# First FFN of a diffusion-transformer layer: VectorE's order of work at the end of each round

## What was changed

In every round but the last, the two splits due after the last unit and that unit's modulation rows are no longer made ahead of the adds. The splits are made behind adds 2 and 5 (counted from 0), the modulation rows behind adds 9 and 15. Which splits and rows a round makes stays the same.

```diff
                 for u in range(units - (g == LAST)):
                     whole(g, u)
                     low(g, u)
+                    if u == units - 1:
+                        continue
                     for j in due(u):
                         split_lo(dve, PIECES * g + j)
                     for m in products(units * g + u) if g < LAST else ():
                         modulate(m)
                 if g < LAST:
+
+                    splits, rows = due(units - 1), products(units * (g + 1) - 1)
                     for y in range(ys):
                         add(g, y)
+                        if y in (2, 5):
+                            split_lo(dve, PIECES * g + splits[(y - 2) // 3])
+                        if y in (9, 15) and (y - 9) // 6 < len(rows):
+                            modulate(rows[(y - 9) // 6])
```

## The computation

```python
def modulated_norm(x, g, mod, i):
    return rmsnorm(x, g) * (1 + mod[i + 1]) + mod[i]

def swiglu(h, wg, wu, wd):
    return (jax.nn.silu(h @ wg) * (h @ wu)) @ wd

# inside the layer; D_MODEL = 1024, D_FF = 2816
mod_x = (jax.nn.silu(c) @ w_ada[l] + b_ada[l]).reshape(B, N_MOD, D_MODEL)...
mod_c = (jax.nn.silu(c_ctx) @ w_ada[l] + b_ada[l]).reshape(N_MOD, D_MODEL)
x = x + 0.5 * mod_x[2] * swiglu(modulated_norm(x, norm_ffn1[l], mod_x, 0), ffn1_wg[l], ffn1_wu[l], ffn1_wd[l])
xc = xc + 0.5 * mod_c[2] * swiglu(modulated_norm(xc, norm_ffn1[l], mod_c, 0), ffn1_wg[l], ffn1_wu[l], ffn1_wd[l])
px = modulated_norm(x, norm_mix[l], mod_x, 3) @ w_in[l]
...
```

## The kernel as it stood

| what | value |
|---|---|
| time, median of three runs | 2100.52 us |
| time of the profiled execution | 2098.28 us |
| span of its slowest core (core 7) | 2096.5 us |
| spans of all cores | 2080.6 to 2096.5 us |
| PE busy on that core | 1827.3 us, 87% |
| VectorE (DVE) busy | 1099.3 us, 52% |
| ScalarE (ACT) busy | 613.5 us, 29% |
| mean granted clock of TensorE, cores 0 to 7 | 0.943 to 0.933 |

### Its profile

One profiled execution on the slowest core, in us unless ns is written; L12 is line 12 of the kernel. 1 busy time (PEld: TensorE's weight loads), 2 busy tenths in 40 slices (PEclk: granted clock), 3 DMA queues, 4 the chain that ended last, 5 costly groups with the idle time before them and its releaser, 6 DMA issues. The chain is left out here.

```text
span 2096.5 us, 27284 instructions; the slowest of 8 cores (2080.6 to 2096.5 us)
## 1 busy us (share of the span) xinstructions
PE 1827.3 (87%) x11433; PEld 1522.3 (73%) x11433; DVE 1099.3 (52%) x1886; ACT 613.5 (29%) x953; POOL 94.3 (4%) x108
## 2 busy tenths in 40 slices
PE   4999999999999999999998889978338888886798
PEld 1588888787887888888787668876127777774576
DVE  4753434434444344453840226665875666636787
ACT  3521121110211102112431321125434444423575
POOL 0310000000000000000000000000002121100100
PEclk8999999999999999999999989998659999958899
DMA  8431121311222113211111230221000102004895
GB/s 283 133 121 59 62 81 54 107 63 69 91 76 95 62 70 96 76 61 41 41 51 41 60 111 21 80 85 58 0 0 2 48 35 82 7 1 137 314 298 194
DMA packets 60601, 176.38 MB, mean 84 GB/s; under 512 B 6176, under 2 KB 12096, under 8 KB 58048
## 3 DMA queue, kind: packets, MB, share of 16 engines
q1 hardware_dynamic: 60480, 174.64, 25.0%
HBM read 169.09 MB, written 5.54 MB: 83 GB/s over the span
## 5 line engine op out<-in xcount | busy, mean ns | idle before, releaser
L170 PE MATMUL ffn_ps<-h_lo,ffn_w_hi 128*128 128x512 f32 (+1 forms) x1184 | 418.9, 354 | 3.1 <-DVE ffn_w_lo L617 3.1
L171 PE MATMUL ffn_ps<-h_hi,ffn_w_lo 128*128 128x512 f32 (+1 forms) x1184 | 418.0, 353 | 0.0
L172 PE MATMUL ffn_ps<-h_hi,ffn_w_hi 128*128 128x512 f32 (+1 forms) x1184 | 417.6, 353 | 0.0
L170 PEld LDWEIGHTS ffn_ps<-h_lo,ffn_w_hi 128*128 128x128 f32 x1184 | 224.9, 190 | 34.2 <-DVE ffn_w_lo L617 3.4
L172 PEld LDWEIGHTS ffn_ps<-h_hi,ffn_w_hi 128*128 128x128 f32 x1184 | 224.6, 190 | 30.6
L171 PEld LDWEIGHTS ffn_ps<-h_hi,ffn_w_lo 128*128 128x128 f32 x1184 | 224.8, 190 | 30.3 <-issue 0.2
L747 DVE TENSOR_TENSOR ffn_a_whole<-ffn_a_whole,ffn_ps 128x512 f32<-128x512 f32 (+1 forms) x66 | 39.5, 599 | 351.2 <-PE ffn_ps L172 350.0
L760 DVE SCALAR_TENSOR_TENSOR first<-ffn_ps,gate,first 128x512 f32<-128x512 f32 (+1 forms) x264 | 170.6, 659 | 88.7 <-PE ffn_ps L172 88.6
L170 PE MATMUL ffn_ps<-ffn_a_lo,ffn_w_hi 128*128 128x512 f32 (+1 forms) x528 | 190.0, 360 | 20.9 <-DVE first L760 20.7
L171 PE MATMUL ffn_ps<-ffn_a_hi,ffn_w_lo 128*128 128x512 f32 (+1 forms) x528 | 189.0, 358 | 0.0
L172 PE MATMUL ffn_ps<-ffn_a_hi,ffn_w_hi 128*128 128x512 f32 (+1 forms) x528 | 188.8, 358 | 0.0
(11 more groups left out here) (398 smaller groups left out, 3185.0 us busy)
## 6 DMA issues: line engine op xcount, KB each, us to landing
ffn_raw<-in_w_ffn_dram SPq DMA_DIRECT2D x66, 512.0 KB, 4.9
ffn_squares<-in_w_ada_late_dram SPq DMA_DIRECT2D x32, 512.0 KB, 4.2
row<-in_w_ada_late_dram SPq DMA_DIRECT2D x32, 512.0 KB, 3.9
ada_ada_w<-in_w_ada_dram SPq DMA_DIRECT2D x6, 2048.0 KB, 18.4
projection_raw<-in_w_rw_dram SPq DMA_DIRECT2D x15, 512.0 KB, 5.1
first<-in_w_gu_dram SPq DMA_DIRECT2D x6, 1024.0 KB, 14.6
beta<-in_w_gu_dram SPq DMA_DIRECT2D x6, 1024.0 KB, 14.4
alpha<-in_w_gu_dram SPq DMA_DIRECT2D x5, 1024.0 KB, 10.4
```

The lines of the kernel that those rows point to most:

```text
L170: pe.matmul(out, whi, alo, start=start, stop=False)
L171: pe.matmul(out, wlo, ahi, start=False, stop=False)
L172: return pe.matmul(out, whi, ahi, start=False, stop=stop)
```

## Expected

TensorE was taken to set the time in the first FFN's rounds, its gaps ended by VectorE's first adds. 2100.5 less 20.7 of stops and 5 of clock gives 2075 us, range 2067 to 2086.

## On the chip

The edit saved 1.3% of the run time.

The changed kernel takes 2072.32 us (median of four runs, 2063.82 to 2080.01), the kernel before 2101.09 us (median with the runs beside it). The ratio is 0.9873, with a 95% interval of 0.9844 to 0.9902: about 27 us, or 1.3%, faster.

What follows compares the result with a forecast made beforehand.

Steps and rivals of the forecast that it cites:

- the 20.7 us that TensorE waited for the first adds: First FFN rounds, one core: TensorE's ten stops for VectorE's first adds, 20.7 us in all, counted as wholly gained.
- 5 us on the granted clock: Rounds with a long stop, clock 0.98: if stops cause it, some three rounds regain 1.7 us each, about 5 us.
- a split or a row between the adds would be absorbed: Between a round's adds: each delays the next add at most 1.3 us, made good over two or three adds; no stop.
- nothing to be given back at the next round's start: Next round's start: the moved splits are due only then, about 25 us later, so no time is lost there.
- Its strongest way to a slower kernel: The 830 us of rounds: clock about 0.95 without pauses, costing about 40 us, ending near 2120 us; chance of slower 0.03.

## Afterwards

### Why the prediction was right

The main cause is shown. In the kernel before, VectorE made two weight splits and up to two modulation rows at a round's end before it added the first down product, and TensorE, which has four banks for these products, stood still in nine rounds (and once more, for 0.4 us, in the last round, which the change leaves alone); the first down product to the last took 883 us on average over the cores, and 855.3 us with the adds first. Those 28 us, about 22 of stops and about 6 of lowered clock behind them, account for the measured gain (2101.09 to 2072.32 us, ratio 0.9873, about 27 us).

- The prediction took the 20.7 us that TensorE waited for the first adds as fully regained. Nine of the ten stops went, 20.3 us; the tenth, 0.4 us, is in the last round and stayed. The profile's wait times are a little short, as they count from the modelled end of a matmul, 0.39 us behind its start, while matmuls follow each other every 0.23 us: 0.16 us at each of nine stops, 1.5 us in all. And the first matmul behind each stop is followed by the next after 0.34 us instead of 0.23 us, 1.0 us in all.
- It put 5 us on the granted clock, on the reading that rounds with a mean clock of 0.98 instead of 1.00 had paid for their long stops. The finer windows show that each such round holds a stretch of about 3.4 us at half clock, which costs about 1.6 us (matmuls of 512 columns start 0.43 us apart there instead of 0.23 us); core 7 had three of them, the other cores three to six. On core 7 the sum is 20.3 + 1.5 + 1.0 + 4.9 = 27.7 us against the 28.0 us measured. That the stop brings it on, and not the weight loads that go out together behind it, is shown: stops made by idle sums on VectorE, with a DMA share of 0.00, lowered the clock in the same way, and bunched loads without a stop did not.
- It said that a split or a row between the adds would be absorbed. It was: VectorE's idle time before the next add fell from 0.61 to 0.18 us and was 0.61 again one add later, and TensorE was busy for all of each round (82.7 of 82.7 us). Even both splits behind the third add and both rows behind the sixth stopped nothing.
- It expected nothing to be given back at the next round's start. Nothing was: from one round's last add to the next one's it is 82.6 us in the nine rounds that follow the first, on every core.
- Its strongest way to a slower kernel was that TensorE without pauses would be granted less clock, 0.95 on average. The ten rounds ran at 1.00 on all eight cores of the execution that has a trace. The other three have none; single cores had a mean clock down to 0.927 over the whole program there, against 0.939 to 0.949 in the traced one, and in which part is not known. The median gained even so.
- Where it was thin: it treated splits and rows as one block that costs its length. With the rows alone moved, the down products took 859.4 and 860.7 us on the two cores with an undisturbed clock; with the splits alone moved, 855.3 to 855.5 us on all, the whole gain. So there are about 3.3 us of slack (three products of 1.36 us less an add of 0.75 us) by which the first add may start late before the fifth product has to wait for its bank, and only what goes beyond it costs: where the first add came 6.0 us behind VectorE's last low part, TensorE stood for 2.7 us. And it didn't see that the longest stops on core 7 (3.4 and 4.2 us) had a weight load ahead of them that landed late, for which ScalarE waited 1.7 and 2.5 us and with it the second split, the rows and the adds. Moving the splits takes this wait out of the adds' way too, and what stays ahead of them, two rows of together 2.3 us, fits into the slack: so that half alone is enough.

On the clock, the Trainium skill (TensorE: Matmul & The Clock Gate, "What's actually happening") says that a clock gate halves the array's clock, from 2.4 to 1.2 GHz, by how busy TensorE has lately been; by that rule the granted clock of 0.50 behind the stops is what is to be expected, and the windows behind the stops agree with it (0.50).

### What to carry to other kernels

Before an engine starts a batch of side work, ask how much slack the buffers ahead of it hold: four banks with 1.36 us of matmuls each covered about 3.3 us here, so one of two pieces of side work could have stayed, but not both, and not one that waits for a load. Put the evictions (here the adds, which empty the banks) on which the bottleneck engine depends first, and lay side work between them in pieces that their idle time makes good within a few evictions. Price a stop of TensorE above its length: here the stops cost about 20 us of waiting and, on average over the cores, some 6 us more of half clock (four stretches of 3.4 us).

### What the runs showed of the hardware

- A stop of TensorE can cost clock as well as time. In the rounds of these traces no stop of up to 1.6 us was followed by half clock. One of 1.9 us, made by idle sums on VectorE, was so on four of eight cores, one of 3.7 us on all eight. In the kernel before and with the idle sums, stops of 2.1 to 3.3 us went either way, on the same core and with the same work; all 45 longer ones were followed by it. The stretches were about 3.4 or 6.8 us long and cost up to about 1.6 and 3.3 us.
- A second loss was not expected at all. In the one run with idle sums on VectorE, which made stops of up to 5.5 us, all eight cores at times fell to a granted clock of 0.81, for about 162 or about 262 us (with further stops inside most of these), though TensorE was otherwise busy. Within the rounds this began 7 to 10 us behind the end of a stop: of 2.5 us on two cores, 3.7 us on two, 4.3 us on six, and 4.9 or 5.5 us on four. First to last down product took 927 to 947 us, where 855.3 us plus about 27 us of waiting would make 882 us: the clock cost 45 to 65 us, more than the stops themselves. On cores 4 to 7 some 14 us of that belong to an earlier stretch at 0.81, which the added stops did not cause.
- That earlier stretch, from about 93 to about 255 us, was seen in three of the five executions traced after a change: on cores 0 to 3, 6 and 7 with the modulation rows alone moved, on 4 to 7 with the idle sums, on 2 to 5 with the bunched work, and on none with the whole change or the splits alone, nor in the kernel before. It cost a core 13.7 us (869.0 against 855.3 us), and it too began 5 to 10 us behind a stop, the 3.1 us that TensorE waits for a first weight split. But that stop is on every core of every trace, so it alone does not decide. It always struck both cores of a pair (0 and 1, 2 and 3, 4 and 5, 6 and 7), and can set cores of one launch some 14 us apart.
- The Trainium skill (TensorE: Matmul & The Clock Gate, "Seeing it yourself") tells of a limiter that takes a whole die to 13/16 of the clock, 0.81, once a third core of it runs dense matmuls, and holds it while the load lasts. The value agrees. Here in one execution it held one pair of each die with the other pair at 1.00, in the two others a whole die, once with a pair of the second; each time it ended while the load went on.
- Not settled: what decides whether a stop is followed by a fall of the clock, to half or to 0.81, and whether the kernel before met the 0.81 stretches more often than the changed one. Its one trace has none in the rounds, and neither has the changed kernel's.
